# The first feed-forward of a decoder step as two stages of seven half-size block products each

### What is the reference?

```python
D_MODEL, SEQ, DEC_SEQ, D_FF = 1024, 1024, 8, 2816

def swiglu(h, w_in, w_out):
    a, b = jnp.split(h @ w_in, 2, axis=-1)
    return (jax.nn.silu(a) * b) @ w_out

    ada = (cs @ w_ada[l] + b_ada[l]).reshape(B, N_ADA, D_MODEL)
    sh1, sc1, gt1, sh2, sc2, gt2, sh3, sc3, gt3 = [ada[:, j] for j in range(N_ADA)]
    h = modulate(rmsnorm(x, g_ffn1[l]), sh1, sc1)
    x = x + 0.5 * gt1[:, None] * swiglu(h, w_ffn1_in[l], w_ffn1_out[l])
    h = modulate(rmsnorm(x, g_mix[l]), sh2, sc2)
    out, ... = token_mixer(h, ...)                 # w_in, gMLP, mLSTM, w_out
    x = x + gt2[:, None] * out
    h = modulate(rmsnorm(x, g_ffn2[l]), sh3, sc3)
    x = x + 0.5 * gt3[:, None] * swiglu(h, w_ffn2_in[l], w_ffn2_out[l])
```

### What was edited?

The up projection (1024 rows of weights by two halves of 2816 columns) and the down projection are each cut into two by two blocks, and multiplied by the scheme of seven products and fifteen block sums (Strassen, in Winograd's form). In the first stage the weights are the A blocks (a gate tile and the value tile beside it, each 512 rows of depth by 128), the normalised input the B blocks (512 channels by 516 rows); the seven input operands are made and split once and kept in SBUF. The weight sums S1 to S4 are made for each of 22 tiles on VectorE. The products are gathered from PSUM into the four result blocks, and silu and product give the hidden tiles. Their sums T1 to T4 are made on GpSimd, and seven operands of each of the 11 tile pairs are stored to an HBM buffer, 264 KB each. In the second stage they are read back product by product with the down weights, whose sums are made on VectorE again. A product is now 258 rows wide, half of a block. The conditioning sums go in pairs of groups, spread over the steps. What follows the feed-forward works in four units of 258 rows and no longer in three.

The diff, cut to its core:

```diff
-W3 = T // 3
-UNITS = [(0, W3), (W3, W3), (2 * W3, W3)]
-WP = SEQ - 2 * W3
+TH = T // 2
+U = TH // 2
+NU = 4
+UNITS = [(U * n, U) for n in range(NU)]
...
+DVE_G = LEAD_G + 2
+NPAIR = (NG - DVE_G) // 2
+PAIR_OPS = 2 * KT * 2
+UP_PAIRS = 14
...
+OP_OF = {1: "A11", 2: "A12", 3: "S4", 4: "A22", 5: "S1", 6: "S2", 7: "S3"}
+X_OF = {1: "B11", 2: "B21", 3: "B22", 4: "T4", 5: "T1", 6: "T2", 7: "T3"}
+X_ORDER = ["B11", "B21", "T2", "T3", "T1", "T4", "B22"]
+X_PLACE = ["T1", "T4", "B22", "T3", "B11", "T2", "B21"]
+QUARTER = {"A11": 0, "A12": 1, "A21": 2, "A22": 3}
+NS = 9
+EARLY = 5
+GENERIC = 5
...
+def up_products():
+    seq = [(1, 0), (1, 1), (1, 2), (2, 0), (2, 1)]
+    for b in range(NF):
+        seq += [(i, b) for i in ((6, 7, 5, 4, 3) if b < 2 else (6, 2, 7, 5, 4, 3) if b == 2 else (1, 6, 2, 7, 5, 4, 3))]
+    return seq
+UPS = up_products()
+UP_AT = {key: t for t, key in enumerate(UPS)}
+NUP = len(UPS)
+def f_tile(b):
+    return b // 2 + FB * (b % 2)
+def op_lo_on_pool(q):
+    i, b = UPS[q]
+    return i in (1, 4) or q < EARLY
...
+DORDER = [1, 2, 7, 6, 4, 5, 3]
+FRESH = (1, 7, 4, 5)
+G_KIND = ["B11", "B21", "B22", "T1", "T2", "T3", "T4"]
+ND = len(DORDER) * FB
+DS = 6
+BANK_ORDER = [4, 5, 6, 7, 2, 3, 0, 1]
+D_AFTER = (1, 6, 6, 2, 2, 2)
+STREAMED = {2: 1, 6: 3, 4: 3, 3: 1}
+DOWN_TURNS = {0: 14, 2: 15, 4: 16}
...
+                for q in range(3):
+                    op_low(pool, q)
+                pool.wait_ge(*h_made(4))
+                pool.tensor_tensor(x_raw["T1"][:, :, :], x_part("B12"), x_part("B11"), ALU.subtract).then_inc(*t1_made.up())
+                for q in range(3, EARLY):
+                    op_low(pool, q)
+                def g_sums(b):
+                    j = b // 2
+                    pool.wait_ge(*h2_made(b + 1))
+                    if j:
+                        pool.wait_ge(*g_stored(112 * j))
+                    else:
+                        pool.wait_ge(*done("adaT", 9))
+                    pool.tensor_tensor(g_of("T1"), g_of("B12"), g_of("B11"), ALU.subtract).then_inc(*g_made.up())
+                    pool.wait_ge(*g_made.now())
+                    pool.tensor_tensor(g_of("T3"), g_of("B22"), g_of("B12"), ALU.subtract).then_inc(*g_made.up())
+                    pool.tensor_tensor(g_of("T2"), g_of("B22"), g_of("T1"), ALU.subtract).then_inc(*g_made.up())
+                    pool.wait_ge(*g_made.now())
+                    pool.tensor_tensor(g_of("T4"), g_of("T2"), g_of("B21"), ALU.subtract).then_inc(*g_made.up())
+                for t, (i, b) in enumerate(UPS):
+                    q = t + 4
+                    if EARLY <= q < NUP and op_lo_on_pool(q):
+                        op_low(pool, q)
+                    if i == 3 and b % 2:
+                        g_sums(b)
...
+                for t, (i, b) in enumerate(UPS):
+                    if t < GENERIC:
+                        continue
+                    if i == 1:
+                        s_copy(b)
+                    if i == 2:
+                        sa_silu(b)
+                    if t + 5 < NUP:
+                        op_high(t + 5)
                     else:
+                        d_high(t + 5 - NUP)
+                    if i == 3:
+                        act.wait_ge(*c12_made(b + 1))
+                        act.activation(u2[:, :], u2[:, :], ACT.Silu).then_inc(*c12_silu.up())
...
+                def x_low(o):
+                    dve.wait_ge(*x_hi_done(X_ORDER.index(o) + 1))
+                    dve.tensor_tensor(x_lo[o][:, :, :], x_source(o), x_hi[o][:, :, :].bitcast(F32), ALU.subtract).then_inc(*x_lo_done.up())
+                    assert x_lo_done.n == X_ORDER.index(o) + 1
+                def part_sum(kind, b):
+                    q = UP_AT[{"S1": 5, "S2": 6, "S3": 7, "S4": 3}[kind], b]
+                    op_freed(dve, q)
+                    raw, out = up_raw[b % 2], op_raw[q % NS][:, :]
+                    if kind == "S1":
+                        dve.wait_ge(*up_raw_in[b % 2](16 * (b // 2 + 1)))
+                        ins = dve.tensor_tensor(out, raw[:, QUARTER["A21"], :], raw[:, QUARTER["A22"], :], ALU.add)
+                    elif kind == "S3":
+                        ins = dve.tensor_tensor(out, raw[:, QUARTER["A11"], :], raw[:, QUARTER["A21"], :], ALU.subtract)
+                    elif kind == "S2":
+                        dve.wait_ge(*s_made(s_count("S1", b)))
+                        ins = dve.tensor_tensor(out, op_raw[UP_AT[5, b] % NS][:, :], raw[:, QUARTER["A11"], :], ALU.subtract)
+                    else:
+                        dve.wait_ge(*s_made(s_count("S2", b)))
+                        ins = dve.tensor_tensor(out, raw[:, QUARTER["A12"], :], op_raw[UP_AT[6, b] % NS][:, :], ALU.subtract)
+                    ins.then_inc(*s_made.up())
+                    assert s_made.n == s_count(kind, b)
...
+                def gathered(i, b):
+                    s, at = halves_of(s_at(b)[:, :]), up_banks(i, b)
+                    f = b % 2
+                    dve.wait_ge(*done("up", i, b))
+                    if i == 6:
+                        dve.wait_ge(*s_kept(b + 1))
+                        if b:
+                            dve.wait_ge(*h2_made(b))
+                        dve.tensor_tensor(halves_of(u2[:, :]), s, both_banks(at), ALU.add).then_inc(*u2_made.up())
+                    if i == 7:
+                        dve.tensor_tensor(s, s, both_banks(at), ALU.add).then_inc(*u3_made.up())
+                    if i == 5:
+                        dve.wait_ge(*u3_made(b + 1))
+                        if b >= 2:
+                            dve.wait_ge(*g_stored(112 * (b // 2)))
+                        dve.tensor_tensor(halves_of(hid1[:, f, TH:T]), s, both_banks(at), ALU.add).then_inc(*c22_made.up())
+                    if i == 4:
+                        dve.wait_ge(*c22_made(b + 1))
+                        dve.tensor_tensor(s, s, both_banks(at), ALU.subtract).then_inc(*c21_made.up())
+                    if i == 3:
+                        dve.tensor_tensor(halves_of(u2[:, :]), halves_of(u2[:, :]), both_banks(at), ALU.add).then_inc(*c12_made.up())
+                def hidden(i, b):
+                    f = b % 2
+                    if i == 4:
+                        dve.wait_ge(*sa_kept(b + 1))
+                        dve.wait_ge(*c21_made(b + 1))
+                        dve.tensor_tensor(hid1[:, f, 0:TH], sa_buf[f][:, :], s_at(b)[:, :], ALU.mult).then_inc(*h1_made.up())
+                    if i == 3:
+                        dve.wait_ge(*c12_silu(b + 1))
+                        dve.wait_ge(*c22_made(b + 1))
+                        dve.tensor_tensor(hid1[:, f, TH:T], hid1[:, f, TH:T], u2[:, :], ALU.mult).then_inc(*h2_made.up())
+                def pair_turned(c, half):
+                    dve.wait_ge(*done("pairT", c, half))
+                    link(dve, dve.tensor_reduce(ada_red[:, :], ps[:, 4:8, U:U + P], axis=AX.X, op=ALU.add), dve_step)
+                    pair_bias(dve, c, half, ada_red[:, :])
+                def d_low(q):
+                    s = q % DS
+                    dve.wait_ge(*d_hi_w(q + 1))
+                    dve.tensor_tensor(dw_lo[s][:, :], d_w_source(q), dw_hi[s][:, :].bitcast(F32), ALU.subtract).then_inc(*d_lo.up())
+                    dve.wait_ge(*d_hi_g(q + 1))
+                    dve.tensor_tensor(dg_lo[s][:, :], dg_raw[s][:, :], dg_hi[s][:, :].bitcast(F32), ALU.subtract).then_inc(*d_lo.up())
+                for t, (i, b) in enumerate(UPS):
+                    if t < GENERIC:
+                        continue
+                    gathered(i, b)
+                    for kind, f in S_STEPS.get(t, ()):
+                        part_sum(kind, f)
+                    if t + 4 < NUP:
+                        if not op_lo_on_pool(t + 4):
+                            op_low(dve, t + 4)
+                    hidden_first = i == 4
+                    ops = ADA_STEPS.get(t, [])
+                    for e in ops[:2]:
+                        pair_ops(dve, e)
+                    if hidden_first:
+                        hidden(i, b)
+                    for e in ops[2:]:
+                        pair_ops(dve, e)
+                    if i == 3:
+                        hidden(i, b)
+                    if t >= NUP - 4:
+                        d_low(t - (NUP - 4))
+                    if t in ADA_TURNS:
+                        pair_turned(*ADA_TURNS[t])
...
+                def evacuate(n):
+                    kind = DORDER[n]
+                    for pos in range(8):
+                        uu, m = divmod(pos, 4)
+                        bank = BANK_ORDER[pos]
+                        src = ps[:, bank, 0:U]
+                        dve.wait_ge(*done("dn", n, pos))
+                        if n in DOWN_TURNS:
+                            dve.tensor_reduce(pair_red[:, pos:pos + 1], ps[:, bank, U:U + P], axis=AX.X, op=ALU.add).then_inc(*dve_step.up())
+                        if kind == 2:
+                            dve.wait_ge(*x_in[m](32))
```

(174 more changed lines are left out.)

1100 lines of the change are left out of this document (674 added, 426 removed).

### What did one profiled run look like?

How to read it: one execution, slowest core, us unless ns; L and a number is a source line. 1 busy time by engine, 2 the same in 40 slices (tenths; PEclk the granted TensorE clock), 3 DMA queues, 4 the chain that set the end, 5 groups by cost and what they waited for, 6 DMA issues and landing times.

```text
span 1432.9 us, 21591 instructions; the slowest of 8 cores (1425.7 to 1432.9 us)
## 1 busy us (share of the span) xinstructions
PE 1341.6 (94%) x9001; PEld 1301.2 (91%) x9001; DVE 913.8 (64%) x1750; ACT 456.5 (32%) x651; POOL 355.8 (25%) x114
## 2 busy tenths in 40 slices
PE   1799999999999999999999989789999999979997
PEld 1599999999999999999999979678989899869887
DVE  4734959595959585868323678744554445676775
ACT  4331111111111111121121544554352534645563
POOL 1112121212121212122222333444123031424341
PEclk9799999999999999999999999979999999989999
DMA  8624232323233232422020012313232222568761
GB/s 275 228 79 136 89 118 89 118 90 117 105 102 118 89 128 78 143 78 105 30 88 30 19 41 86 144 62 109 81 127 55 114 82 101 198 169 273 232 223 43
DMA packets 26960, 164.49 MB, mean 115 GB/s; under 512 B 3944, under 2 KB 5096, under 8 KB 8176
## 3 DMA queue, kind: packets, MB, share of 16 engines
q1 hardware_dynamic: 26864, 163.12, 34.3%
HBM read 160.37 MB, written 2.74 MB: 114 GB/s over the span
## 4 chain that ended last, share of the span: by engine, by line
PE 81%; DVE 10%; ACT 4%; issue 3%; DMA 1%; POOL 1%; SPq 0%; DVEq 0%; ACTq 0%
PE ps L1781 21%; PE ps L1782 21%; PE ps L1783 21%; PE ps L1790 5%; PE ps L1791 5%; ACT w_hi L606 2%; PE ps L1991 2%; DMA xT<-in_xT 1%; PE ps L1827 1%; DVE w_lo L612 1%; DVE kk L1472 1%; DVE norm_ring L677 1%; POOL w_lo L612 1%; DVE hx L697 1%; PE ps L1981 1%
## 5 line engine op out<-in xcount | busy, mean ns | idle before, releaser
L612 POOL TENSOR_TENSOR w_lo<-w_raw,w_hi 128x2048 fp32r<-128x2048 f32 x66 | 317.1, 4811 | 950.9 <-ACT w_hi L606 950.9
L1781 PE MATMUL ps<-hx,w_hi 128*128 128x344 f32 x1248 | 404.6, 324 | 0.0
L1782 PE MATMUL ps<-hx,w_hi 128*128 128x344 f32 x1248 | 400.8, 321 | 0.0
L1783 PE MATMUL ps<-hx,w_lo 128*128 128x344 f32 x1248 | 398.5, 319 | 0.0
L1781 PEld LDWEIGHTS ps<-hx,w_hi 128*128 128x128 f32 x1248 | 235.5, 189 | 2.5 <-issue 2.2
L1782 PEld LDWEIGHTS ps<-hx,w_hi 128*128 128x128 f32 x1248 | 235.2, 188 | 0.2
L1783 PEld LDWEIGHTS ps<-hx,w_lo 128*128 128x128 f32 x1248 | 235.3, 189 | 0.0
L606 ACT ACTIVATE w_hi<-w_raw 128x2048 fp32r<-128x2048 f32 x102 | 193.1, 1906 | 107.0 <-DMA w_raw<-in_w_stream 106.8
L1305 DVE SCALAR_TENSOR_TENSOR xT<-ps,gate,xT 128x336 f32<-128x336 f32 (+1 forms) x352 | 160.6, 483 | 72.6 <-PE ps L1783 72.5
L1781 PE MATMUL ps<-g_hi,w_hi 128*128 128x344 f32 x528 | 170.2, 322 | 0.0
L1783 PE MATMUL ps<-g_hi,w_lo 128*128 128x344 f32 x528 | 169.7, 321 | 0.0
(11 more groups left out here) (254 smaller groups left out, 2048.4 us busy)
## 6 DMA issues: line engine op xcount, KB each, us to landing
w_raw<-in_w_stream SPq DMA_DIRECT2D x102, 1024.0 KB, 6.1
ada_raw<-in_ada_stream SPq DMA_DIRECT2D x44, 1024.0 KB, 6.2
xT<-in_xT SPq DMA_DIRECT2D x8, 516.0 KB, 10.8
c<-in_c SPq DMA_DIRECT2D x4, 257.0 KB, 5.9
out_c_own<-c_out SPq DMA_DIRECT2D x4, 257.0 KB, 5.0
out_c_smp<-cs_out SPq DMA_DIRECT2D x4, 257.0 KB, 6.0
out_y<-y_sb SPq DMA_DIRECT2D x4, 136.0 KB
ln_g<-in_ln SPq DMA_DIRECT2D x1, 512.0 KB, 8.5
```

What stands on the lines that cost most here:

```text
L612: eng.tensor_tensor(w_lo[SLOT[i]][:, :], w_raw[SLOT[i]][:, :], w_hi[SLOT[i]][:, :].bitcast(F32), ALU.subtract).then_inc(*lo.up())
L1781: pe.matmul(out, sh, mh, start=(first and j == 0), stop=False)
L1782: pe.matmul(out, sh, ml, start=False, stop=False)
L1783: ins = pe.matmul(out, sl, mh, start=False, stop=(last and j == end))
```

### How fast was the old version?

| | before |
|---|---|
| median of 3 runs | 1433.63 us |
| profiled execution, its own time | 1434.61 us |
| span of its slowest core (core 2) | 1432.9 us (cores 1425.7 to 1432.9) |
| TensorE busy (matmul) | 1341.6 us, 94% of the span, 9001 matmuls |
| VectorE busy | 913.8 us, 64% |
| ScalarE busy | 456.5 us, 32% |
| GpSimd busy | 355.8 us, 25% |
| mean granted TensorE clock, slowest core | 0.972 |
| moved by DMA | 164.49 MB, mean 115 GB/s |
| chain of waits, by engine | PE 81%; DVE 10%; ACT 4%; issue 3%; DMA 1%; POOL 1% |

### What happened to the run time?

The kernel now needs 5.5% more time.

The changed kernel takes 1512.22 us (median of 4 runs, 1510.71 to 1515.12) beside 1433.93 us before (4 runs) on the same chip: a ratio of 1.0548, 95% interval 1.0530 to 1.0567. It is 78 us slower. Ratios here leave out executions in which the cores of one half of the chip were granted a lower clock than the others.

The account below looks back on a forecast made before the run. VectorE sets the pace, held out by GpSimd: 85 us start, stages 575 and 246, bubbles 8, so 914 us; with 8 for the transition about 80 us later, taken as 70 for overlap: 1503 us, range 1420 to 1555.

Parts of the forecast that it names:

- the matmul work falls by 86 us: TensorE, feed-forward: 5,544 matmuls of 258 columns replace 4,752 of 344, 660 us for 746 us.
- 457 that the prediction gave TensorE: First stage: TensorE's own work, 457 us, set against 493 us of work on VectorE.
- VectorE's new work: Both stages: with added sums, low halves and recombination, VectorE needs 493 and 234 us, against TensorE's 457 and 220.
- the price of an operation: VectorE: 0.48 us for a 256-column multiply-add, and an estimated 0.7 us for 512 or 516 columns.
- GpSimd holds VectorE out: Both stages: some 85 GpSimd operations of about 1.2 us cost the first stage about 80 us, the second 12.
- the operands are ready at 85 us: Before the first stage: preparing the seven operands lasts until about 85 us.
- the second stage takes 246 us: Second stage: 234 us of VectorE work plus 12 us of holding by GpSimd, against TensorE's 220.
- the transition costs 8 us: After the feed-forward: some 8 us more, with three quarters of the columns still to normalise.
- The two stages' terms: Feed-forward: 575 us for the first stage and 246 us for the second.
- 8 for bubbles: Feed-forward: 8 us for bubbles, added to the start and the two stages to reach 914 us.
- The rival: GpSimd holds out nothing: stages 505 and 240 us, time about 1425 us; no own chance, faster overall got 0.18.

### Why was the prediction right, and where its terms were off?

The main cause. The change takes about 86 us of matmul time away and makes VectorE the engine that sets the pace in the first stage, where it is busy 492 of 521 us, held out by GpSimd for some 70 of them. With the conditioning multiply-adds on VectorE cut to 8 columns, and nothing else, that stage fell from 521 to 466 us and the kernel from 1.055 to 1.010 times the time before: 65 of the 78 us lost. The feed-forward then ends at 844 us, as before the change (843), and the rest of the loss lies behind it. How much of the 65 us is VectorE's total and how much that these sums stand ahead of matmuls that turn them, where TensorE stood for 41 of its 62 idle us, was not separated.

- That the matmul work falls by 86 us, since a matmul costs its columns (157 ns at 344, 118 at 256): right. Matmuls of 258 columns stand 0.12 us apart. With VectorE and GpSimd both relieved the first stage takes 461 us. That it is close to the 457 that the prediction gave TensorE is partly chance: 144 of the 3,696 matmuls in those 457 us, some 17 us, run before the 461 begin, and 19 of the 461 are waits.
- That VectorE's new work (weight sums, low halves, recombination) is more than TensorE's: wrong without the holding, right with it. The prediction counted 493 us of VectorE work and, on top, 80 us of holding by GpSimd; measured are 492 us with the holding in it, and 422 with GpSimd's operations cut to 8 columns. The step that failed is the price of an operation: it took the duration in the trace (0.48 us for 256 columns, an estimated 0.7 for 512), but consecutive operations start 0.40 and 0.60 us apart, as the end of one overlaps the start of the next. Its own counts at these distances (480 at 0.40, 350 at 0.60, the turns 24) give 426 us, 4 from the measured. The Trainium skill (Perfetto Trace Analysis, Optimizing Scalar/DVE Operations) says that the profiled latency holds the data-access overhead about twice, as its write-acknowledgement half overlaps with the next instruction; the trace agrees, with 0.68 us durations 0.60 us apart.
- That GpSimd holds VectorE out for the length of its operations: right in kind. With GpSimd's operations cut to 8 columns VectorE's busy time in the stage fell by 70 us, from 492 to 422, where the prediction had 80. The stage fell by 31 us on the slowest core and by up to 49 on others, less than the holding, as both engines then waited more for each other.
- That the operands are ready at 85 us: the low half of the last of the seven is done at 104 us, 19 later. From 80 to 90 us TensorE was busy 3.6 of 10 us, and from 86.6 to 93.1 us VectorE waited for matmuls that turn conditioning vectors.
- That the second stage takes 246 us because VectorE's work sets it: this failed. It took 279, with VectorE busy 212 of them, so its total of work does not set it. TensorE stood still for 42 of the 279 us, 39 of them for the low half of an operand. Part of it is a chain of handovers: a weight sum on VectorE, its high half on ScalarE, its low half on VectorE, then the matmuls, 3.4 to 4.5 us a step at the end where the matmuls take 2.9. With the sums made two steps ahead the stage lost 10 us, with the next weight block's split moved behind it 5 more. Three of the waits make 30 of the 42 us: 9.2 us at the start of the stage, during which VectorE stood for the load of a conditioning block; 4.4 us at 776 us, 1.6 with the sums two steps ahead; and 16.1 us at 890 us, when ScalarE and then GpSimd split the next weight block and one low half on VectorE took 4.58 us for its usual 0.69. With four of the eight reloads of x (2.1 MB) issued later the kernel took 3 us less, which is not clear of the noise. How the rest over TensorE's 220 us divides was not isolated.
- That the transition costs 8 us: what follows the feed-forward took 604.7 us for 589.6, 15 more.
- The two stages' terms erred in opposite ways (the first 54 us too long, the start and the second 52 too short, 8 for bubbles too many), so 914 us for the end of the feed-forward against a measured 904 is closer than its parts were. That the total, 1503 us, came within 10 us of the measured 1512 is in part luck.
- Not in the prediction: some waits of TensorE are followed by a stretch at the lower clock. After one of 3.26 us the matmuls stood 0.215 us apart and no longer 0.12 until some 5.7 us later, at a granted clock of 0.52; after one of 2.10 us the clock stayed at 1.00. The granted clock over the first stage is 0.963 in the mean, where it was 1.00 before, which is 38 of 521 us at the lower level. Counted in the trace, 189 matmuls of the stage stood some 0.095 us further apart than the rest, so about 18 us of the 86 were given back, and 98 in the second stage gave back 9 more (estimates).

The rival, that GpSimd holds nothing out and the time is about 1425 us, is excluded: the kernel took 1512 us, and cutting only GpSimd's operations to 8 columns took 70 us off VectorE's busy time and brought the kernel to 1479 us.

### What carries over to other kernels?

Fewer multiplications are paid for with additions, and in this kernel other engines make them: before trading, sum the work of the engine that gets the additions over the stage in question, by the distance between its starts, and not by the share of busy time in the whole span. Where VectorE was at 80% beside a full TensorE, there were 20 us in 100 to give away, and the block sums asked for more. Work put on GpSimd to relieve VectorE came back as held time on VectorE: 80 GpSimd operations of the first stage held it for some 70 us, while made on VectorE itself, at 0.60 us each, they would have taken some 48 (an estimate; no run moved them). Then look at each place where the engine in front waits in its fixed order: 41 of TensorE's 62 idle us in the first stage lay before one kind of matmul.

### What did the runs show of the hardware?

Three VectorE operations with their inputs in SBUF, beside a GpSimd operation of 1.56 us, took 2.30 us where 1.27 is usual; of 22 with the second input in PSUM 11 ran beside GpSimd, and none took over 692 ns (median 678). VectorE multiplies with a single tensor input in SBUF were held too, up to 1456 ns for a median of 342. Durations in the trace overlap on VectorE by 0.08 us an operation. A TensorE stall of 3.26 us cost a further 2.2 us or so, as 23 matmuls stood 0.095 us further apart each. In the runs with less VectorE work the cores of one execution differed more (1443.6 to 1476.8 us with GpSimd's operations narrowed, 1500.0 to 1509.0 in the changed kernel). Most of the difference lies in the first stage, 471 to 490 us, with VectorE busy equally long on every core: TensorE's waits before the turns of the conditioning sums were 14 us on some cores and 25 on others, and its granted clock 0.992 and 0.975. What sets a core on the one course or the other stays open.
